# The opening of a conditioned decoder layer in another order, and its weight casts divided otherwise

### What does this kernel compute?

```python
# per batch element: x (4096, 1024), c (1024,); w_ada (1024, 3072); w_in (1024, 8192)
shift, scale, gate = split(c @ w_ada + b_ada, 3)
h = rmsnorm(x, g_pre) * (1 + scale) + shift
p = h @ w_in             # value | glu | silu | u | v | silu | gate A | gate B, 1024 columns each
a = value * sigmoid(glu) # then causal depthwise conv, LayerNorm, silu, * silu(z)
y_a = (...) @ w_conv_out
s = tril(w_s) @ layernorm(gelu(v)) + b_s            # inside chunks of 128 positions
y_b = (gelu(u) * s * silu(zb)) @ w_sgu_out
x = x + gate * ((sigmoid(gA) * y_a + sigmoid(gB) * y_b) @ w_o)
out = rmsnorm(x, g_final)
```

### What does the change do?

- w_ada is handed over in two parts: `w_mod`, 8 blocks of 1 MB, each with all 1024 rows of the 128 shift and 128 scale columns that belong to strip kc of h; and the gate columns.
- For a block, ScalarE forms the first two of the eight products, VectorE adds the other six (256 elements each), TensorE sums over partitions, and column kc of shift and scale is ready.
- x of tile 0 is loaded first, whole; then a w_mod block and a half gate row (512 columns, 0.25 MB) in turn; then the other half gate rows, the first half value rows, x of tile 1, the second half value rows, x of tile 2.
- TensorE works gate columns 0 to 3 of the first tile strip by strip, between the blocks; then gate 4 to 7, value 0 to 3, value 4 to 7. The transposes of tile 1 stand between the last two rows of value 4 to 7.
- GpSimd casts half rows; between four of them it makes the four rstd of tile 1.
- Six buffers instead of two for the gate part of w_ada; gate sums, masked weights and `Cb` come at other tiles.
- Copies to `scr_w`: two more in tile 6 of stage 1, one instead of three in stage 3.

```diff
-P1_CASTS = {1: 1, 2: 1, 3: 1, 4: 1, 7: 1}
+P1_CASTS = {1: 1, 2: 1, 3: 1, 4: 1, 6: 2, 7: 1}
-P3_CASTS = 3
-FIRST_ROWS = 3
+P3_CASTS = 1
+FIRST_ROWS = 2
@@ TensorE
-            for kc in range(6):
-                shift_row(kc)
-            for kc in range(6):
-                transposes(0, kc)
...
-            first_tile("gate", 0)
...
-            first_tile("val", 8)
+            def columns(kc):
+                b = take("col", 0, kc)
+                on.wait_ge("dve_ada", 6 * kc + 6)
+                for k in range(2):
+                    pe.matmul(b[:, 2 * k:2 * k + 2], acc[2 * (kc % 2)][:, k, :], ones32[:, 0:2], start=True, stop=False)
+                    last = pe.matmul(b[:, 2 * k:2 * k + 2], acc[2 * (kc % 2) + 1][:, k, :], ones32[:, 0:2],
+                                     start=False, stop=True)
+                last.then_inc(sem["pe_mod"], 1)
+
+            def weight_row(kind, half, kc, jobs):
+                name = 2 * half + (kind == "val")
+                on.wait_ge("pool_cast", 8 * (half if kind == "gate" else 2 + half) + kc + 1)
+                on.wait_ge(*h_ready(0, kc))
+                for j in range(4 * half, 4 * half + 4):
...
+                    last = pe.matmul(jobs[j][:, :], gluw[name][:, kc, (j % 4) * 128:(j % 4) * 128 + 128],
+                                     h_strip(0, kc), start=(kc == 0), stop=(kc == 7))
...
+            transposes(0, 0)
+            for kc in range(8):
+                columns(kc)
+                if kc > 0:
+                    weight_row("gate", 0, kc - 1, jobs)
+                if kc + 1 < 8:
+                    transposes(0, kc + 1)
+            weight_row("gate", 0, 7, jobs)
+            for kc in range(8):
+                weight_row("gate", 1, kc, jobs)
...
+            for kc in range(8):
+                weight_row("val", 0, kc, jobs)
             for kc in range(6):
+                weight_row("val", 1, kc, jobs)
             for kc in range(8):
                 transposes(1, kc)
+                if kc % 4 == 3:
+                    weight_row("val", 1, 6 + kc // 4, jobs)
@@ ScalarE
+            def ada_first(kc):
+                on.wait_ge("ld_ada%d" % kc, 16)
+                if kc > 1:
+                    on.wait_ge("pe_mod", kc - 1)
+                for rb in range(2):
+                    act.activation(out=acc[2 * (kc % 2) + rb][:, :, :], in_=ada_st[kc][:, rb, :, :], func=AF.Copy,
+                                   scale=col(C_C, rb)).then_inc(sem["act_ada"], 1)
...
+            for u in range(4):
+                x_scale(0, u)
+                if u == 2:
+                    ada_first(0)
+            for kc in range(8):
+                if kc + 1 < 8:
+                    ada_first(kc + 1)
                 h_out(0, kc)
@@ VectorE
             for u in range(4):
                 xprep_a(0, u)
...
+            for kc in range(8):
+                ada(kc, (2, 3, 4))
+                if kc > 0:
+                    modulation(kc - 1)
+                ada(kc, (5, 6, 7))
+            modulation(7)
...
+                if i + 1 < FIRST_ROWS:
+                    for u in range(2):
+                        xprep_a(i + 1, u)
...
                 for j in range(4):
                     glu_val(i, j)
+                if i + 1 < FIRST_ROWS:
+                    for u in range(2, 4):
+                        xprep_a(i + 1, u)
@@ GpSimd
             for n in range(16):
-                cast_rows(n)
+                cast_row(n)
+            for n in range(16, 24):
+                cast_row(n)
             for u in range(4):
+                on.wait_ge("act_xn", u + 1)
                 rstd(u, 5)
+                if u > 0:
+                    cast_row(23 + u)
+            for n in range(27, 32):
+                cast_row(n)
@@ SyncE
+            for u in range(4):
+                load_x(0, u)
             for kc in range(8):
+                load_ada(kc)
+                load_row(kc)
+            for n in range(8, 16):
+                load_row(n)
+            for n in range(16, 24):
+                load_row(n)
             for u in range(4):
                 load_x(1, u)
+            for n in range(24, 32):
+                load_row(n)
             for u in range(4):
                 load_x(2, u)
```

More of the change, by code:

```diff
@@ L101, in pe_order @@
 def pe_order():
-    o = [("row", 0, 0), ("row", 0, 1)] + [("tr", 0, k) for k in range(6)]
-    o += [("mod", 0, 0), ("tr", 0, 6), ("tr", 0, 7)]
+    o = []
     for i in range(NT):
-        if i == 2:
+        if i == 0:
+            o += [("gate", 0, j) for j in range(8)] + [("mod", 0, 5)] + [("val", 0, j) for j in range(4)]
+            o += [("val", 0, j) for j in range(4, 8)] + [("tr", 1, k) for k in range(8)]
+            continue
+        o += [("gate", i, j) for j in range(4)] + [("val", i, j) for j in range(4)]
+        if i == 3:
             o += [("mod", 0, 1), ("mod", 0, 2)]
@@ L109, in pe_order @@
             o += [("mod", 0, 3), ("mod", 0, 4)]
[L110 to L114, removed]
         o += [("gate", i, j) for j in range(4, 8)]
@@ L147 @@
 ORDER = pe_order()
-BANK = {job: n % 8 for n, job in enumerate(ORDER)}
+TURN = (0, 1, 2, 3, 4, 6, 5, 7)
+BANK = {job: TURN[n % 8] for n, job in enumerate(ORDER)}
 PREV = {job: (ORDER[n - 8] if n >= 8 else None) for n, job in enumerate(ORDER)}
-MOD_FREE = [("dve_mod", 2), ("dve_cb", 4), ("dve_cb", 8), ("dve_gate", 1), ("dve_gate", 2), ("act_row", 3)]
+BANK.update({("tr", 0, k): 4 + k % 2 for k in range(8)})
+BANK.update({("col", 0, k): 6 + k % 2 for k in range(8)})
+PREV.update({("tr", 0, k): (("tr", 0, k - 2) if k > 1 else None) for k in range(8)})
+PREV.update({("col", 0, k): (("col", 0, k - 2) if k > 1 else None) for k in range(8)})
+PREV.update({("gate", 0, 4): ("tr", 0, 6), ("gate", 0, 5): ("col", 0, 6), ("gate", 0, 6): ("tr", 0, 7),
+             ("gate", 0, 7): ("col", 0, 7)})
+BANK.update({("tr", 1, k): BANK[("val", 0, k % 4)] for k in range(8)})
+PREV.update({("tr", 1, k): (("val", 0, k) if k < 4 else ("tr", 1, k - 4)) for k in range(8)})
+PREV.update({("gate", 1, k): ("tr", 1, k + 4) for k in range(4)})
+PREV.update({("val", 1, k): ("val", 0, k + 4) for k in range(4)})
+MOD_FREE = [None, ("dve_cb", 4), ("dve_cb", 8), ("dve_gate", 1), ("dve_gate", 2), ("act_mod", 1)]
 def h_ready(i, kc):
-    if i == 0:
-        return ("act_hT" if kc % 2 == 0 else "dve_hT", kc // 2 + 1)
-    return ("act_hT", 4 + 8 * (i - 1) + kc + 1)
+    return ("act_hT", 8 * i + kc + 1)
 def freed_by(job):
     kind, i, n = job
+    if kind == "col":
+        return ("dve_mod", 2 * n + 2)
     if kind == "mod":
         return MOD_FREE[n]
-    if kind == "row":
-        return ("act_row", n + 1)
     if kind == "tr":
@@ L181, in build_nc @@
     x_d = dt_in("x", [S, D])
-    wada_d = dt_in("w_ada", [D, 3 * D])
+    wmod_d = dt_in("w_mod", [8, 128, 2048])
+    wada_d = dt_in("w_ada_gate", [D, D])
     bgate_d = dt_in("b_gate_row", [128, D])
@@ L213, in build_nc @@
         hT = at("hT", 0, [128, 8, 32, 128], BF16)
-        ada_st = [at("ada%d" % k, 8 * KB * k, [128, 2048], F32) for k in range(8)]
+        ada_st = [at("ada%d" % k, 8 * KB * k, [128, 8, 2, 128], F32) for k in range(8)]
         s_all = at("s", 64 * KB, [128, 8, 32, 128], BF16)
@@ L219, in build_nc @@
         gluw = [glu_all[:, k, :, :] for k in range(4)]
-        gate_f = [at("gate_f%d" % k, (112 + 4 * k) * KB, [128, 2, T], F32) for k in range(8)]
-        val_f = [at("val_f%d" % k, (144 + 4 * k + (8 if k > 3 else 0)) * KB, [128, 2, T], F32) for k in range(8)]
+        glu_f = [at("glu_f%d" % k, (128 + 2 * k) * KB, [128, T], F32) for k in range(16)]
         wb = [at("wb%d" % k, (128 + 8 * k) * KB, [128, 8, T], BF16) for k in range(4)]
@@ L225, in build_nc @@
         wo_f = [at("wo_f%d" % k, (128 + 4 * k) * KB, [128, 1024], F32) for k in range(2)]
-        gt_f = [at("gt_f%d" % k, (136 + 4 * k) * KB, [128, 1024], F32) for k in range(2)]
+        gt_f = [at("gt_f%d" % k, (136 + 4 * k) * KB, [128, 1024], F32) for k in range(6)]
         v32 = [at("v32_%d" % k, (136 + 4 * k) * KB, [128, 1024], F32) for k in range(2)]
@@ L234, in build_nc @@
         Rb = [at("R%d" % k, Z + 26 * KB + 2080 * k, [128, 4, NB + 2], BF16) for k in range(4)]
-        acc = at("acc", Z + 26 * KB, [128, 1024], F32)
-        srow = at("srow", Z + 30 * KB, [1, 1024], F32)
+        acc = [at("acc%d" % k, Z + (26 + k) * KB, [128, 2, 128], F32) for k in range(4)]
         yR = [at("yR%d" % k, Z + off * KB, [128, 4, NB], BF16) for k, off in enumerate((34.5, 36.5, 44.5, 46.5))]
@@ L268, in build_nc @@
         ones32 = at("ones32", F + 8 * KB + 1568, [128, 128], F32)
-        small = at("small", F + 8 * KB + 2080, [128, 88], F32)
-        identb = at("identb", F + 8 * KB + 2432, [128, 128], BF16)
-        mrow = at("mrow", F + 8 * KB + 2688, [16, 128], F32)
+        small = at("small", F + 8 * KB + 2080, [128, 96], F32)
+        identb = at("identb", F + 8 * KB + 2464, [128, 128], BF16)
+        mrow = at("mrow", F + 8 * KB + 2720, [16, 128], F32)
```

(172 more changed lines are left out.)

72 lines of the change are left out of this document (20 added, 52 removed).

### What did one profiled run look like?

How to read it: one execution, slowest core, us unless ns; L and a number is a source line. 1 busy time by engine, 2 the same in 40 slices (tenths; PEclk the granted TensorE clock), 3 DMA queues, 4 the chain that set the end, 5 groups by cost and what they waited for, 6 DMA issues and landing times.

```text
span 1375.4 us, 21248 instructions; the slowest of 8 cores (1369.4 to 1375.4 us)
## 1 busy us (share of the span) xinstructions
PE 1332.6 (97%) x6631; PEld 633.6 (46%) x6631; DVE 759.1 (55%) x1205; ACT 587.9 (43%) x947; POOL 423.1 (31%) x360
## 2 busy tenths in 40 slices
PE   4999999999999997999999999999999999999997
PEld 0444444455666543444444444444444444444443
DVE  5167555434555564386277258347538627726834
ACT  0245444337777544245236135325424523613523
POOL 0415545817776042042033033013204203303301
PEclk9999999999999998999999999999999999999999
DMA  9997878667998787575476458368457546646733
GB/s 294 323 298 185 200 143 205 137 155 148 174 167 162 222 170 183 186 239 188 152 229 211 174 188 271 123 214 264 157 163 239 189 151 239 212 164 206 253 125 151
DMA packets 110267, 270.04 MB, mean 196 GB/s; under 512 B 6336, under 2 KB 74320, under 8 KB 92752
## 3 DMA queue, kind: packets, MB, share of 16 engines
q1 hardware_dynamic: 68144, 235.14, 51.6%
q0 software_dynamic: 16640, 16.78, 11.4%
q10 hardware_dynamic: 25376, 16.79, 4.0%
HBM read 249.79 MB, written 50.34 MB: 218 GB/s over the span
## 4 chain that ended last, share of the span: by engine, by line
PE 84%; SPq 5%; DMA 5%; DVE 3%; issue 2%; ACT 0%; POOL 0%; DVEq 0%; POOLq 0%; ACTq 0%
PE ps L360 49%; PE ps L368 8%; PE ps L493 8%; PE ps L535 7%; PE ps L393 7%; PE ps L503 3%; DMA sb_wb<-scr_w 2%; SPq L1448 2%; DMA sb_gfin<-gfin_bc 1%; SPq L1339 1%; DMA sb_ys<-scr_y 1%; SPq L1450 1%; PE ps L382 1%; PE ps L351 1%; DVE sb_small L812 1%
## 5 line engine op out<-in xcount | busy, mean ns | idle before, releaser
L360 PE MATMUL ps<-sb_hT,sb_wb 128*128 128x512 bf16 x2560 | 579.1, 380 | 8.2 <-DMA sb_wb<-scr_w 7.3
L360 PEld LDWEIGHTS ps<-sb_hT,sb_wb 128*128 128x128 bf16 x2560 | 250.7, 98 | 312.4 <-issue 14.0
L1311 POOL TENSOR_TENSOR sb_S<-sb_S,sb_sq 128x512 f32<-128x512 f32 x56 | 83.2, 1486 | 455.1 <-ACT sb_sq L694 450.4
L360 PE MATMUL ps<-sb_hT,sb_glu_all 128*128 128x512 bf16 x896 | 198.4, 379 | 0.9 <-ACT sb_hT L556 0.9
L1323 POOL TENSOR_TENSOR sb_t32a<-sb_ys,sb_meanB 128x512 f32<-128x512 bf16 x64 | 83.5, 1314 | 193.6 <-DVE sb_meanB L1043 104.3
L360 PEld LDWEIGHTS ps<-sb_hT,sb_glu_all 128*128 128x128 bf16 x896 | 86.8, 98 | 101.8 <-issue 2.8
L1139 DVE TENSOR_TENSOR sb_mbt<-ps,sb_sg 128x512 bf16<-128x512 f32 x64 | 44.3, 692 | 142.8 <-PE ps L368 140.2
L368 PE MATMUL ps<-sb_ys,sb_wb 128*128 128x512 bf16 x512 | 121.0, 379 | 0.0
L493 PE MATMUL ps<-sb_wb,sb_hT 128*128 128x512 bf16 x512 | 120.9, 379 | 0.0
L535 PE MATMUL ps<-sb_s,sb_wb 128*128 128x512 bf16 x512 | 120.9, 379 | 0.0
L763 ACT ACTIVATE sb_sg<-ps 128x512 bf16<-128x512 f32 x64 | 38.2, 597 | 178.7 <-PE ps L360 178.7
(11 more groups left out here) (124 smaller groups left out, 1484.6 us busy)
## 6 DMA issues: line engine op xcount, KB each, us to landing
sb_wb<-scr_w SPq DMA_DIRECT2D x128, 1024.0 KB, 7.2
sb_xn<-x SPq DMA_DIRECT2D x32, 512.0 KB, 17.1
sb_xf<-x SPq DMA_DIRECT2D x32, 512.0 KB, 10.8
out<-sb_xf SPq DMA_DIRECT2D x30, 512.0 KB, 3.6
scr_w<-w_in POOLq DMA_DIRECT2D x10, 1024.0 KB, 20.1
sb_ada<-w_ada SPq DMA_DIRECT2D x8, 1024.0 KB, 20.2
scr_a<-sb_aTs ACTq DMA_DIRECT2D x16, 512.0 KB, 15.3
sb_R<-scr_a SPq DMA_DIRECT2D x32, 256.0 KB, 7.1
```

The lines of the kernel that those rows point to most:

```text
L360: last = pe.matmul(b[:, :], w[:, kc, (n % 4) * 128:(n % 4) * 128 + 128], h_strip(i, kc), start=(kc == 0), stop=(kc == 7))
L1311: pool.tensor_tensor(out=S2[:, :], in0=S2[:, :], in1=sq[j % 2][:, :], op=ALU.add).then_inc(sem["pool_s2"], 1)
```

### What were the times without the change?

| | |
|---|---|
| time, median of 3 | 1376.44 us (1376.24 to 1378.62) |
| the profiled execution's own time | 1377.01 us |
| its span (slowest core) | 1375.4 us |
| spans of the 8 cores | 1369.4 to 1375.4 us |
| TensorE busy | 1332.6 us (97%) |
| VectorE, ScalarE, GpSimd busy | 55%, 43%, 31% |
| mean DMA rate | 196 GB/s |

### What did the forecast say?

The prediction took TensorE to bound the kernel nearly everywhere. It summed 8 us from the opening, less 1 for a new wait, plus 9.7 from stage 3: 16.7 us off 1376.4, so about 1360 us, between 1352 and 1369.

### Did it help?

Slower: a run takes 1.0% more time than it did.

The changed kernel takes 1391.77 us (median of 6 runs, five of them from 1389.37 to 1393.53; the sixth was disturbed), against 1379.1 us of the kernel before in the same measurement: a ratio of 1.0102, 95% interval 1.0084 to 1.0121. By that ratio it is about 14 us slower (12.7 us by the medians), where 16 us less were forecast.

What follows compares the result with a forecast made beforehand.

Steps and rivals of the forecast that it cites:

- the other side: Tile 6's two copies delay stage 2's loads, 10 us; the opening loses 3 us: 1380 us; chance of slower 0.02.
- Stage 3: With one copy to scr_w the weight piece lands in time: 7.0 us of wait plus 2.7, 9.7 us gained.
- The opening: Start of the kernel: tile 1 starts near 76.5 us, 8 us earlier, with transfers the tighter limit.

### Why was the prediction wrong?

**Main cause.** The two casts that the change added to tile 6 of stage 1 kept the DMA engines full (share 0.98 and 1.13 in the two stretches of 10 us from 280 us, where the kernel before had 0.45 and 0.65). Into that fell the last store of the GLU product's first half, on which the first load of stage 2 waits. It took 22.1 us to land instead of 3.2, the load after it 10.5 instead of 3.0, and TensorE stood still for 24.3 us on the slowest core and 14.1 to 24.3 over all. The casts alone, put into the kernel before, made it slower by 1.14% with a wait of the same size; with the casts divided as before, the changed kernel had no such wait and a ratio of 1.0013 (0.9994 to 1.0032); with the two casts in tiles 3 and 4 instead, and stage 3 still relieved, it was faster than the kernel before, at a ratio of 0.9941. This is shown.

**How the delay arises.** With none, one and two casts added in tile 6 the store took 3.0, 10.7 and 22.1 us. The store was not shut out: from 286 to 307 us, while it was in flight, its queue moved 1111 packets in 29.1% of the engines' time beside 1251 packets and 52.7% of the casts' queue, and it landed ten us ahead of a cast issued 13.7 us before it. The Trainium skill, DMA: Bandwidth & Descriptors, section Queues, rings and completion order, says that each engine takes turns between the queues that have work, a packet at a time. By that rule a short store behind a backlog of casts is slowed by sharing rather than made to wait for all of it; the trace agrees, though the turns were not equal throughout (395 packets of the store's queue beside 1220 from 272 to 285 us). On core 1 the store also had an earlier one of its own queue ahead of it, issued at 266.58 us and landed at 300.3. That is not needed for the delay: on core 0 the earlier one had landed by 287.5 us, and the store, issued at 286.34, still took 21.3.

**The step that failed.** The forecast priced the two casts in tile 6 at nothing in its sum, and named their harm (the last stores and the loads of stage 2 held back, 10 us) only as the other side, with a chance of 2%. Measured, that term was 27 us: 24.3 of wait and 2.8 of a low clock. The trace of before had what was needed. One weight load and one cast, with stores and loads of 0.25 to 0.5 MB between them, already filled the engines from 260 to 280 us (shares 1.07 and 1.04); the store was issued at 288.58 us and landed in 3.2; its load was issued at 291.81, landed at 294.8 and was needed at 296.94, and such loads take a median of 7.1 us over the whole run. So there were 8.6 us between the full stretch and the store, and 2 us of slack behind the load. In stage 3 three copies had kept the engines full for 40 us, some 13 us each; two more of them on a stretch that was full to 280 us would by that estimate end at about 307 us, on top of the store. Even as the other side the forecast took the price of stage 3 (7 us of wait) for the new place, where the chain behind the casts is two transfers long.

**Stage 3: right.** Removing two of three copies was forecast to give 9.7 us: a wait of 7.03 us for a weight piece and 2.7 us of a low clock behind it. On the slowest core stage 3 got 11.4 us shorter. With the two casts in tiles 3 and 4, the step against the changed kernel with the old division was 0.72%, 10 us. The 9.7 us are those of the core with the longest wait: on the other seven, TensorE waited 3.6 to 5.6 us for weight pieces in all, and on cores 0 to 3 that same step was 6.4 us.

**The opening: mis-sized.** Forecast was a start of tile 1 at 76.5 us, 8 us earlier. It came at 85.6 to 90.0 us over the cores, on average 1.3 us later than before (87.5 against 86.2), although the first weight product ran at 26 us instead of 47. Stage 2 then began 1.9 us earlier on average (293.8 against 295.7). With the casts divided as before, the rest of the change gave 1.8 us on cores 0 to 3 (1370.2 against 1372.0) and nothing that could be measured in the time of the slowest core. Three terms were off. The products behind the last w_mod block began at 53.35 us, not 46: the last of the 12.6 MB loaded up to it (12 MiB; the forecast had 12.3) landed at 46 us where 40 were reckoned, and the engines took 7.4 us behind it instead of about 5. The last half rows landed by 77.6 us (read in the run where GpSimd cast them as they came), where 67 us and several were reckoned. And the tail behind that landing, for which the forecast named one cast, the transposes (3.7 us) and four products (0.9 us by its rate), is 8 us: it holds about five rows of four products each and 32 transposes at 3.8 us. With x of tile 1 loaded last, TensorE got through its products with no wait and then stood 11 us for x; with GpSimd's casts first, the waits for casts shrank and tile 1 began later still, at 93.1 us on average. In the kernel before, too, TensorE waited for x of tile 1, 2.34 us, ahead of its transposes. So the landing of the 21 MB and the chain behind it set tile 1's start, before as after, and work that TensorE does early only makes room for a longer wait. How many of the us behind the landing are due to GpSimd doing casts and rstd in one order is not shown.

**Left open.** From 20.7 to 39.1 us ScalarE waited for each w_mod block to land, 4.6 us apart, where 1.31 MB at the 311 to 339 GB/s of those stretches take 3.9 to 4.2; why they came further apart was not taken apart. The last two blocks were there before ScalarE got to them. There VectorE's three sums took 2.3 us beside GpSimd's casts at 46 us, against 1.3 at first, and TensorE's granted clock was 0.51 from 44 to 50 us, but neither was tried alone. Open too is why, with the casts in tiles 3 and 4, GpSimd stood 19 to 26 us before the second of two casts in tile 4, with no wait that the profile shows; the rows of h that it makes next came late (TensorE waited up to 4.2 us for them), a likely part of why that place gave 8 us and not 12.7.

### What carries over to other kernels?

Before a transfer is moved to where the engines that compute are busy, look at what the DMA engines do there and which transfers follow on each other's landing at the next turn of stages: a chain of store, then load, then matmul has only the slack that is left when both transfers are quick (2 us here). In this kernel a copy off the critical path was cheap where it ended before that chain began: with the same two copies in tile 6 the changed kernel was 14 us slower than the one before, with them in tiles 3 and 4 it was 8 us faster. And here starting products early gained next to nothing, as the next tile waited for the same bytes: count the bytes to the last landing, and then all the work that must follow it.

### What did the runs show of the hardware?

A store of 0.5 MB took 2.9 to 3.2 us at a DMA share of 0.38 to 0.45, 10.7 us with one more 1 MB cast in DRAM ahead of it, and 22.1 to 23.1 us with two: some 7.5 us more for the first cast and 11 to 12 more for the second. A cast in DRAM that landed in 16.6 us in the kernel before took 46.1 us behind two others, with the DMA share at 1 and only 107 to 156 GB/s moved from 280 to 300 us. TensorE was idle from 294 us; its granted clock was 1.00 from 292 to 296 us, 0.59 from 296 to 300 and 0.50, 1.2 instead of 2.4 GHz, from 300 to 324, which is 6 us into the work behind the wait. The first eight products there took 3.62 us instead of 1.89, and the pause cost 2.8 us beyond its own length.
